# High and low activations side by side: one 512-column product for both in eleven projection stages, the second half moved by ScalarE

## The chip, the core and the metric

The kernel runs on one core of one Trainium2 chip. The metric is the device time of one execution in microseconds (us), as the median of several executions. TensorE (PE) multiplies and writes PSUM, VectorE (DVE) and ScalarE (ACT) work element by element, GpSimd (POOL) starts a side stream of weights and adds a few squares, and SyncE (SP) starts the main weight stream.

## What is computed

Two transformer layers and a pooling layer over 256 tokens of width 2048, in float32, batch 1. Cut to what matters here:

```python
proj = n @ w_in                       # layer 1: projections of the normalized input
h = x + concat([gla_out, nsa_out]) @ w_out
h = h + (silu(m @ w_gate) * (m @ w_up)) @ w_down        # m = rms_norm(h)
# layer 2 (even): query, key, value projections of tokens and of a context, two attentions, gate, output
q, kv, z = split(n2 @ ev_w_in);  kv_ctx = n_ctx @ ev_w_in[kv]
# layer 3 (odd): u, z = split(n3 @ od_w_in);  pooling of u over windows of 2, 4, 8, 16 tokens, gate, output
```

Nearly all the work is products of a 2048-wide activation with a weight matrix that is read once from memory.

## The kernel before, in words

**Precision in three products.** Weights and activations are each split into a high part, rounded to the fast 4-byte format of TensorE (`F32R`), and a low part, what is left. A product is the sum of three: high weight by high activation, high weight by low activation, low weight by high activation. `half_products` (L546 to L557) issues them for one tile of 128x128 weights, called a block here: L554, L555 and L556, each with 256 columns (the tokens), all added up in one PSUM region of 128x256.

**Steps and stages.** A step makes one output tile of 128 features by 256 tokens from 16 blocks (48 products), in two halves of 8 blocks. The table `STAGES` lists the stages and their numbers of steps: the projections of layer 1 (`last`, `conv`, `gout`, `nkv`, `nq`), its outputs (`outg`, `outn`), the feed-forward net in three chunks (`up0`, `down0`, `up1`, `down1`, `up2`, `up2b`, `down2`), layer 2 (`ev_kv`, `ev_q`, `ev_q2`, `ev_z`, `ev_out`) and the pooling layer (`od_u`, `od_z`, `pool`, `od_out`). In the up stages even steps are gate tiles and odd steps up tiles. `ev_kv` makes two output tiles per step, one of the tokens and one of the context.

**Who does what in step s.** SP loads the two weight halves of a step (512 KB each) into one of four slots of `raw` once `lo_ready` says that the slot's old content is used. ACT rounds them to `w_hi` (`hi`, L1038), for step s+1 while step s runs. DVE subtracts to get `w_lo` (`lo`, L1385), again for step s+1. PE runs step s into PSUM bank s mod 2. When step s is done (`halves_used`), DVE reads the bank: `scaled_read` (its product is L1564) multiplies by the row of 1/rms, `copy_read` (L1551) copies, `kv_read` (L1926) copies two tiles, and `up_read` (L1915) multiplies into `up_x`; after an odd up step `split_out` (L1859, L1863, L1865) multiplies gate and up tile and splits the result into `b_hi` and `b_lo`. Each read counts up `dve_read`, which frees the bank for step s+2 and lets ACT go on where it needs the result.

**Order of the work.** Each engine runs its own program in order; a wait holds up all that stands behind it on that engine. DVE's body of a step is: `lo` of the next step, the step's piece of a chain, one or more pieces of a side product with a second weight stream (`add_mod`, L1406), the wait for the end of the step, the read. ACT's body is: `hi` of the next step, its piece of the chain, and in up stages the `Silu` of a gate tile (`gate_silu_steps`, L1023), which waits for DVE's read of that tile. The chains (`l1_chain`, `ev_chain`, `pool_chain`) carry the attentions, the recurrence and the pooling, in slots, one per step, on PE, DVE and ACT; PE's piece follows its products of the same step.

**Memory.** `a_hi`, `a_lo`, `b_hi`, `b_lo` are four regions of 16 KB per partition, tile f of each being 256 columns.

Of the kernel before, what the change touches and what calls it, by code (L numbers as in the profile page):

```python
# [29 lines left out]
P = 128  # L30
T = 256
# [209 lines left out]
def build(nc, x, ctx_in, w_main, w_side, cols_in, cons_in, gla_masks_in, counts_in, gate_w2_in, cmp_w2_in, out):  # L241
    stack = ExitStack()
    with stack:
# [21 lines left out]
        a_hi = at("a_hi", A, [P, 16, T], F32R)  # L265
        a_lo = at("a_lo", A + 16 * K, [P, 16, T], F32R)
        b_hi = at("b_hi", B, [P, 16, T], F32R)
        b_lo = at("b_lo", B + 16 * K, [P, 16, T], F32R)
# [102 lines left out]
        e_prob_t = at("e_prob_t", A + 8 * K, [P, 2, 4, TT, P])  # L371
# [173 lines left out]
        def _(pe):  # L545
# [12 lines left out]

            def step(stage, i, k, act, kt=16, free=None, second=None, split=None):
# [4 lines left out]
                for c in range(2):  # L564
                    pe.wait_ge(lo_ready, i * 4 + (2 * s + c + 1))
                    nb = min(8, kt - 8 * c)
                    splits = split or [None, None]
                    mm = half_products(ps[:, par, 0:T], c, par, range(nb), *act, 8 * c, c == 0, c == 1, splits[0])
# [290 lines left out]
            for stage in ("conv", "gout", "nkv", "nq"):  # L859
                run(stage, (a_hi, a_lo), chain=chain)  # L860
# [118 lines left out]
            run("ev_kv", (b_hi, b_lo), second=(a_hi, a_lo), split=[("norm_lo", normed("ev", -1)), None], chain=chain)  # L979
            run("ev_q", (b_hi, b_lo), chain=chain)  # L980
            run("ev_q2", (b_hi, b_lo), chain=chain)
# [6 lines left out]
            run("od_u", (a_hi, a_lo), split=[("norm_lo", normed("od", -1))])  # L988
# [48 lines left out]
        def _(act):  # L1037
# [9 lines left out]
            def ahead(stage, first=0, extra=None, squared=None, of=None, chain=None):  # L1047
# [13 lines left out]
                def body(i, k):  # L1061
# [1159 lines left out]
```

## Time and profile before

| what | us |
|---|---|
| median of 3 executions | 2111.84 (2109.4 to 2112.32) |
| the profiled execution, own time | 2116.58 |
| its span, first to last instruction | 2114.7 |
| PE busy | 2053.2 (97%) |
| DVE busy | 1560.6 (74%) |
| ACT busy | 894.2 (42%) |
| mean granted TensorE clock | 0.979 of 2.4 GHz |

Busy time of PE is the union of its instructions, from the start of each to an end that is modelled, so that products which follow one another overlap in it. How fast PE goes is read from the distance of the starts of two products. The windows below are stages: each starts with the first product of a stage and ends with the first of the next.

### The profile page before, as it was taken

To read this page: it belongs to the slowest core of one execution; us is meant where nothing else is said; L and a number is where in the kernel's file an instruction comes from. 1 tells how busy PE (TensorE), PEld (TensorE's weight loads), DVE (VectorE), ACT (ScalarE), POOL (GpSimd) and SP (SyncE) were. 2 spreads that over 40 slices of the span, in tenths; PEclk is the share of its full clock that TensorE was granted. 3 is DMA by queue.
4 is the path that set the end of the run, shared out by engine and by line. 5 is a ranking of instruction groups with operands and counts; after the bars stand their busy time and mean duration, and the time that the engine had idled before them with its cause. 6 is when DMAs were issued, how large, how long until landed. Compare 5 with 4: busy or idle time off the path is not lost.

```text
span 2114.7 us, 41780 instructions
## 1 busy us (share of the span) xinstructions
PE 2053.2 (97%) x16266; PEld 1998.6 (95%) x16266; DVE 1560.6 (74%) x2056; ACT 894.2 (42%) x1178; POOL 171.4 (8%) x264
## 2 busy tenths in 40 slices
PE   7999999999999999999999998999999997999997
PEld 7999998999999999999999998998889996999997
DVE  6985667657777867777877877668887777677755
ACT  6543446554433333433333364236454444344442
POOL 0000000020000000000001111010000121000010
PEclk9999999999999999999999999999999998999998
DMA  6444452346666866666877865566546772558552
GB/s 227 165 157 137 172 187 102 118 172 208 230 231 217 274 246 231 226 230 222 272 251 265 298 213 176 178 223 219 194 165 214 267 274 101 197 198 277 192 189 99
DMA packets 119576, 434.43 MB, mean 205 GB/s; under 512 B 13216, under 2 KB 13600, under 8 KB 119216
## 3 DMA queue, kind: packets, MB, share of 16 engines
q1 hardware_dynamic: 90672, 328.11, 45.2%
q0 software_dynamic: 28800, 104.87, 14.2%
q8 instruction: 72, 1.18, 0.2%
q14 instruction: 32, 0.26, 0.0%
HBM read 430.83 MB, written 2.10 MB: 205 GB/s over the span
## 4 chain that ended last, share of the span: by engine, by line
PE 80%; DVE 11%; DMA 4%; ACT 2%; issue 2%; POOL 0%; POOLq 0%; ACTq 0%; SPq 0%; DVEq 0%
PE ps L554 24%; PE ps L556 23%; PE ps L555 23%; DVE w_lo L1390 4%; DMA side<-w_side 3%; DVE mod_sum L1406 2%; PE ps L624 2%; PE ps L629 1%; PE ps L953 1%; PE ps L963 1%; ACT w_hi L1045 1%; DMA raw<-w_main 1%; PE ps L668 1%; DVE sq L1462 0%; PE ps L635 0%
## 5 line engine op out<-in xcount | busy, mean ns | idle before, releaser
L1045 ACT ACTIVATE w_hi<-raw 128x1024 fp32r<-128x1024 f32 x610 | 631.7, 1055 | 624.9 <-PE ps L556 610.1
L554 PE MATMUL ps<-a_hi,w_hi 128*128 128x256 f32 x3024 | 867.0, 287 | 6.1 <-DVE a_lo L1472 4.1
L555 PE MATMUL ps<-a_lo,w_hi 128*128 128x256 f32 x3024 | 860.1, 284 | 0.0
L556 PE MATMUL ps<-a_hi,w_lo 128*128 128x256 f32 x3024 | 859.8, 284 | 0.0
L1390 DVE TENSOR_TENSOR w_lo<-raw,w_hi 128x1024 fp32r<-128x1024 f32 x610 | 734.3, 1245 | 107.2 <-ACT w_hi L1045 106.3
L554 PEld LDWEIGHTS ps<-a_hi,w_hi 128*128 128x128 f32 x3024 | 585.0, 193 | 11.8 <-issue 7.5
L555 PEld LDWEIGHTS ps<-a_lo,w_hi 128*128 128x128 f32 x3024 | 585.2, 194 | 1.0 <-issue 1.0
L556 PEld LDWEIGHTS ps<-a_hi,w_lo 128*128 128x128 f32 x3024 | 584.9, 193 | 0.0
L554 PE MATMUL ps<-b_hi,w_hi 128*128 128x256 f32 x1920 | 553.5, 288 | 5.5 <-DVE b_lo L1472 4.7
L555 PE MATMUL ps<-b_lo,w_hi 128*128 128x256 f32 x1920 | 546.4, 285 | 0.0
L556 PE MATMUL ps<-b_hi,w_lo 128*128 128x256 f32 x1920 | 546.4, 285 | 0.0
L554 PEld LDWEIGHTS ps<-b_hi,w_hi 128*128 128x128 f32 x1920 | 371.6, 194 | 8.3 <-issue 7.2
L555 PEld LDWEIGHTS ps<-b_lo,w_hi 128*128 128x128 f32 x1920 | 372.0, 194 | 1.5 <-issue 1.4
L556 PEld LDWEIGHTS ps<-b_hi,w_lo 128*128 128x128 f32 x1920 | 371.6, 194 | 0.0
L1406 DVE SCALAR_TENSOR_TENSOR mod_sum<-side,csil,mod_sum 128x1024 f32<-128x1024 f32 x240 | 302.2, 1280 | 14.7 <-DMA side<-w_side 11.1
L479 POOL DMA_DIRECT2D side<-w_side x200 | 108.9, 544 | 1479.2 <-DVE mod_sum L1406 976.5
L1023 ACT ACTIVATE sg<-up_x 128x256 f32<-128x256 f32 x44 | 18.4, 418 | 257.9 <-DVE up_x L1915 257.9
L1915 DVE TENSOR_TENSOR up_x<-ps,rstd 128x256 f32<-128x256 f32 x88 | 37.1, 421 | 45.9 <-PE ps L556 45.7
L1564 DVE TENSOR_TENSOR pr<-ps,rstd 128x256 f32<-128x256 f32 x29 | 12.3, 423 | 69.8 <-PE ps L556 69.8
L520 POOL TENSOR_TENSOR sq_sum<-sq_sum,sq_tile 128x256 f32<-128x256 f32 x45 | 42.8, 951 | 189.5 <-ACT sq_tile L1059 189.5
L1823 DVE TENSOR_TENSOR res<-ps,res 128x256 f32 (+1 forms) x48 | 20.3, 423 | 35.3 <-PE ps L556 35.3
L624 PEld LDWEIGHTS ps<-cons,mod_sum 128*128 128x128 f32 x256 | 35.7, 224 | 8.1 <-DVE mod_sum L1406 8.0
(304 smaller groups left out, 1268.7 us busy)
## 6 DMA issues: line engine op xcount, KB each, us to landing
raw<-w_main SPq DMA_DIRECT2D x610, 512.0 KB, 4.2
side<-w_side POOLq DMA_DIRECT2D x200, 512.0 KB, 4.5
x_tok<-x_in SPq DMA_DIRECT2D x4, 512.0 KB, 7.2
ctx_tok<-ctx_tok SPq DMA_DIRECT2D x1, 2048.0 KB, 11.0
y_out<-o_tok SPq DMA_DIRECT2D x4, 512.0 KB, 2.8
table<-counts_tab SPq DMA_DIRECT2D x1, 512.0 KB, 12.0
cons<-cons_in SPq DMA_DIRECT2D x1, 478.0 KB, 10.8
table<-masks_in SPq DMA_DIRECT2D x1, 448.0 KB, 10.6
```

The costliest lines, as they stand in the source:

```text
L479: pool.dma_start(side[:, n % 2, :], src).then_inc(side_full[n % 2], 16)
L520: pool.tensor_tensor(sq_sum[:, :], sq_sum[:, :], sq_tile[:, k % 2, :], ALU.add)\
L554: pe.matmul(out_ap, wh, act_hi[:, kt, :], start=first and n == 0, stop=False)
L555: pe.matmul(out_ap, wh, act_lo[:, kt, :], start=False, stop=False)
L556: mm = pe.matmul(out_ap, wl, act_hi[:, kt, :], start=False, stop=last and n == len(blocks) - 1)
L624: mm = pe.matmul(ps[:, MOD_BANK.get(stage, 7), vecs * t + c:vecs * t + c + 1], mod_sum[:, c, t * P:(t + 1) * P], ones[:, 0:1], start=True, ...
L629: return pe.transpose(ps[0:ncols, bank, at_col:at_col + rows], src_ap, ident[base:base + rows, base:base + rows])
L668: mm = pe.matmul(ps[:, 7, 32 * kv:32 * kv + 2 * N_CMP], side[:, c % 2, b * P:(b + 1) * P], n_x[:, kv, j, :], start=j == 0, stop=j == CMP_W ...
L1045: act.activation(w_hi[:, slot, :], raw[:, slot, :], ACT.Copy).then_inc(hi_ready, 1)
L1390: dve.tensor_tensor(w_lo[:, slot, :], raw[:, slot, :], w_hi[:, slot, :].bitcast(F32), ALU.subtract)\
L1406: ins = dve.scalar_tensor_tensor(out=mod_sum[:, c, :], in0=side[:, n % 2, :], scalar=value, in1=mod_sum[:, c, :], op0=ALU.mult, op1=ALU.add)
L1915: dve.tensor_tensor(up_x[:, k % 2:k % 2 + 1, :], psum_tile(bank), rstd_row, ALU.mult)\
```

## The change

The two 16-tile regions of high and low activations become one tensor of 16 tiles by 2 by 256, so that the high and the low part of a tile adjoin in memory. In the stages listed in `JOINT` a block is two products: high weight by 512 columns (high and low activation at once, into a whole PSUM bank), and low weight by 256 columns into the bank's first half. The bank's two halves have then to be added. ACT moves the second half to the place of the result (`low_half`), and DVE adds the first half to it, and multiplies afterwards where it multiplied before. All other stages (`last`, `conv`, `outg`, `outn`, `down0` to `down2`, `ev_z`, `ev_out`, `od_z`, `pool`, `od_out`) keep three products of 256 columns.

```diff
+JOINT = ("gout", "nkv", "nq", "up0", "up1", "up2", "up2b", "ev_kv", "ev_q", "ev_q2", "od_u")
...
-        a_hi = at("a_hi", A, [P, 16, T], F32R)
-        a_lo = at("a_lo", A + 16 * K, [P, 16, T], F32R)
...
+        a_act = at("a_act", A, [P, 16, 2, T], F32R)
+        b_act = at("b_act", B, [P, 16, 2, T], F32R)
+        a_hi, a_lo = a_act[:, :, 0, :], a_act[:, :, 1, :]
+        b_hi, b_lo = b_act[:, :, 0, :], b_act[:, :, 1, :]
...
+            def joint_products(bank, c, par, act, first, last, split=None):
...
+                slot = 2 * par + c
+                for b in range(8):
+                    wh, wl = w_hi[:, slot, b * P:(b + 1) * P], w_lo[:, slot, b * P:(b + 1) * P]
+                    kt = 8 * c + b
...
+                    pe.matmul(ps[:, bank, :], wh, act[:, kt, :, :], start=first and b == 0, stop=False)
+                    mm = pe.matmul(ps[:, bank, 0:T], wl, act[:, kt, 0, :], start=False, stop=last and b == 7)
+                return mm
...
             def extra(i, k):
-                if k % 2:
-                    return
                 s = FIRST[stage] + k
...
-                act.wait_ge(dve_read, i * 2 + (dve_reads(stage) + k + 1))
                 act.wait_ge(S("gate_y"), i + (silus + k // 2 + 1))
+                if k % 2 == 0:
+                    return
+                act.wait_ge(dve_read, i * 2 + (dve_reads(stage) + k))
                 act.activation(sg[:, 0, :], up_x[:, 0, :], ACT.Silu).then_inc(silu_ready, 1)
...
+            def low_half(stage, i, k, dst):
+
+                s = FIRST[stage] + k
+                act.wait_ge(halves_used, i * 4 + (2 * s + 2))
+                act.wait_ge(dve_read, i * 2 + (dve_reads(stage) + k))
+                for n, tile in enumerate(dst(k)):
+                    ins = act.activation(tile, ps[:, 2 * n + s % 2, T:2 * T], ACT.Copy)
+                ins.then_inc(S("low_out"), 1)
...
                     if extra is not None:
                         extra(i, k)
+                    if low is not None:
+                        low_half(stage, i, k, low)
...
+            def scaled_sum_read(stage, t0):
+                def read(i, k, bank):
+                    dve.wait_ge(S("low_out"), low_outs(stage, k))
+                    y = pr[:, t0 + k:t0 + k + 1, :]
+                    then(dve.tensor_tensor(y, psum_tile(bank), y, ALU.add))
+                    dve.tensor_tensor(y, y, rstd_row, ALU.mult).then_inc(dve_read, 1)
+                return read
...
-                        dve.tensor_tensor(up_x[:, k % 2:k % 2 + 1, :], psum_tile(bank), rstd_row, ALU.mult)\
-                           .then_inc(dve_read, 1)
+                        y = up_x[:, k % 2:k % 2 + 1, :]
+                        dve.wait_ge(S("low_out"), low_outs(name, k))
+                        then(dve.tensor_tensor(y, psum_tile(bank), y, ALU.add))
+                        dve.tensor_tensor(y, y, rstd_row, ALU.mult).then_inc(dve_read, 1)
```

`sum_read` does the same without the multiplication for `ev_q`, `ev_q2` and `od_u`, and `kv_read` adds two tiles. `then` makes the next instruction of DVE wait for this one. One scratch tensor of the attention (`e_prob_t`) moves to another place in the same region.

How the instructions stand, as the built programs list them (the second list of each pair has the line numbers of the changed file; a wait in brackets names its semaphores):

TensorE, in `ev_q` where one step ends, the attention scores of the slot follow (two products of 512 columns) and the next step begins, first before, then after (`w_hi`, `w_lo` are the weights, `b_act` is the joined activation tensor):

```order
L554 MATMUL ps<-b_hi,w_hi 128x256
L555 MATMUL ps<-b_lo,w_hi 128x256
L556 MATMUL ps<-b_hi,w_lo 128x256
L963 MATMUL ps<-pr 128x512 [waits e_rope]
L963 MATMUL ps<-pr 128x512
L554 MATMUL ps<-b_hi,w_hi 128x256 [waits lo_ready,dve_read]
L555 MATMUL ps<-b_lo,w_hi 128x256
L556 MATMUL ps<-b_hi,w_lo 128x256
```

```order
L575 MATMUL ps<-b_act,w_hi 128x512
L576 MATMUL ps<-b_act,w_lo 128x256
L990 MATMUL ps<-pr 128x512 [waits e_rope]
L990 MATMUL ps<-pr 128x512
L575 MATMUL ps<-b_act,w_hi 128x512 [waits lo_ready,dve_read]
L576 MATMUL ps<-b_act,w_lo 128x256
```

A block is two products instead of three, the 512 columns stand in one instruction, and the places of the attention products and of the waits are the same.

ScalarE, the loop of `up0`, an even and an odd step (`w_hi<-raw` rounds a weight half of the next step, `sg<-up_x` is the Silu, `up_x<-ps` moves the second half of the bank), first before, then after:

```order
L1045 ACTIVATE w_hi<-raw 128x1024 [waits halves_used]
L1044 REGISTER_ALU [waits raw_full1]
L1045 ACTIVATE w_hi<-raw 128x1024 [waits halves_used]
L1021 ISA
L1022 REGISTER_ALU [waits dve_read]
L1023 ACTIVATE sg<-up_x 128x256 [waits gate_y]
L1044 REGISTER_ALU [waits raw_full2]
L1045 ACTIVATE w_hi<-raw 128x1024 [waits halves_used]
L1044 REGISTER_ALU [waits raw_full3]
L1045 ACTIVATE w_hi<-raw 128x1024 [waits halves_used]
```

```order
L1072 ACTIVATE w_hi<-raw 128x1024 [waits halves_used]
L1046 REGISTER_ALU
L1077 REGISTER_ALU [waits gate_y]
L1078 ISA [waits halves_used]
L1080 ACTIVATE up_x<-ps 128x256 [waits dve_read]
L1071 REGISTER_ALU [waits raw_full2]
L1072 ACTIVATE w_hi<-raw 128x1024 [waits halves_used]
L1072 ACTIVATE w_hi<-raw 128x1024 [waits halves_used,raw_full3]
L1049 REGISTER_ALU [waits gate_y]
L1050 ACTIVATE sg<-up_x 128x256 [waits dve_read]
L1077 REGISTER_ALU
L1080 ACTIVATE up_x<-ps 128x256 [waits dve_read,halves_used]
```

The Silu moved from the even step, ahead of the rounding of the next weights, to the odd step, behind it; at the end of both steps there now stands a wait for PE and a move out of PSUM.

VectorE, around the end of a step of `nq` with attention work (first before, then after; `pr` holds the result, `low_out` counts ACT's moves):

```order
L1800 TENSOR_TENSOR prob_117<-prob_117,at_coef 128x512
L1564 TENSOR_TENSOR pr<-ps,rstd 128x256 [waits halves_used]
L1390 TENSOR_TENSOR w_lo<-raw,w_hi 128x1024 [waits hi_ready] x2
L1749 TENSOR_TENSOR ps<-ps,cons 128x256 [waits at_sc]
L1750 TENSOR_REDUCE at_max<-ps 128x2 [waits dve_link]
```

```order
L1855 TENSOR_TENSOR prob_115<-prob_115,at_coef 128x512
L1613 TENSOR_TENSOR pr<-ps,pr 128x256 [waits low_out,halves_used]
L1614 TENSOR_TENSOR pr<-pr,rstd 128x256 [waits dve_link]
L1435 TENSOR_TENSOR w_lo<-raw,w_hi 128x1024 [waits hi_ready] x2
L1804 TENSOR_TENSOR ps<-ps,cons 128x256 [waits at_sc]
L1805 TENSOR_REDUCE at_max<-ps 128x2 [waits dve_link]
```

The read waits for ACT as well as for PE, and is an addition and a multiplication.

## Rows read from the trace of the kernel before

**Rows 1.** The page: busy time, share of the span and instructions of each engine.

```profile
PE 2053.2 (97%) x16266; PEld 1998.6 (95%) x16266; DVE 1560.6 (74%) x2056; ACT 894.2 (42%) x1178; POOL 171.4 (8%) x264
```

**Rows 2.** The page: the chain that ended last, by engine.

```profile
PE 80%; DVE 11%; DMA 4%; ACT 2%; issue 2%; POOL 0%; POOLq 0%; ACTq 0%; SPq 0%; DVEq 0%
```

**Rows 3.** Windows nq, up0, up2, ev_q, ev_q2: length, busy by engine, clock, DMA.

```profile
292.31:360.73 68.42, 66.47 (x508) 61.74 (x507) 51.88 (x107) 36.28 (x74) 0.00 (x0) 1.00 0.39 134
475.75:666.16 190.41, 189.19 (x1575) 188.67 (x1573) 146.51 (x184) 77.29 (x89) 10.69 (x17) 1.00 0.65 223
1059.86:1135.94 76.08, 74.66 (x593) 74.45 (x594) 58.16 (x71) 26.20 (x30) 8.76 (x16) 0.95 0.79 268
1395.17:1464.94 69.77, 69.14 (x501) 61.80 (x500) 56.61 (x77) 35.05 (x50) 8.45 (x16) 1.00 0.69 241
1464.94:1551.62 86.68, 86.68 (x578) 75.04 (x578) 73.43 (x115) 39.53 (x71) 8.45 (x16) 1.00 0.55 194
```

**Rows 4.** Timeline of PE in up0, clock 1.00: start us, length us, instruction.

```profile
563.10 0.28 PE L554 MATMUL ps<-a_hi,w_hi 128*128 128x256 f32 x1
563.22 0.28 PE L555 MATMUL ps<-a_lo,w_hi 128*128 128x256 f32 x1
563.34 0.28 PE L556 MATMUL ps<-a_hi,w_lo 128*128 128x256 f32 x1
563.46 0.28 PE L554 MATMUL ps<-a_hi,w_hi 128*128 128x256 f32 x1
```

**Rows 5.** Timeline of PE early in up1, clock 0.5.

```profile
771.33 0.41 PE L554 MATMUL ps<-a_hi,w_hi 128*128 128x256 f32 x1
771.55 0.41 PE L555 MATMUL ps<-a_lo,w_hi 128*128 128x256 f32 x1
771.76 0.41 PE L556 MATMUL ps<-a_hi,w_lo 128*128 128x256 f32 x1
```

**Rows 6.** Timeline of PE in ev_q: attention products in full 4-byte precision, merged.

```profile
1458.91 1.89 PE L953 MATMUL ps<-e_prob_t,pr 128*128 128x256 f32 x8
1460.64 1.88 PE L963 MATMUL ps<-pr 128*128 128x512 f32 x4
1462.36 0.38 PE L629 MATMUL ps<-cons,e_prob 128*128 128x128 f32 x2
```

**Rows 7.** Timeline of DVE, two steps of up0; in brackets the idle time before.

```profile
563.66 0.42 DVE L1915 TENSOR_TENSOR up_x<-ps,rstd 128x256 f32<-128x256 f32 x1 [0.98 <-PE ps L556]
565.60 2.36 DVE L1390 TENSOR_TENSOR w_lo<-raw,w_hi 128x1024 fp32r<-128x1024 f32 x2 [1.51 <-ACT w_hi L1045]
567.87 2.48 DVE L1406 SCALAR_TENSOR_TENSOR mod_sum<-side,csil,mod_sum 128x1024 f32<-128x1024 f32 x2
570.26 0.42 DVE L1915 TENSOR_TENSOR up_x<-ps,rstd 128x256 f32<-128x256 f32 x1
570.72 0.42 DVE L1859 TENSOR_TENSOR gated<-up_x,sg 128x256 f32<-128x256 f32 x1
571.17 0.29 DVE L1863 CAST b_hi<-gated 128x256 fp32r<-128x256 f32 x1
571.50 0.42 DVE L1865 TENSOR_TENSOR b_lo<-gated,b_hi 128x256 fp32r<-128x256 f32 x1
571.85 2.35 DVE L1390 TENSOR_TENSOR w_lo<-raw,w_hi 128x1024 fp32r<-128x1024 f32 x2
```

**Rows 8.** Timeline of ACT in the same two steps.

```profile
564.20 0.42 ACT L1023 ACTIVATE sg<-up_x 128x256 f32<-128x256 f32 x1 [5.24 <-DVE up_x L1915]
564.52 3.08 ACT L1045 ACTIVATE w_hi<-raw 128x1024 fp32r<-128x1024 f32 x3
569.42 1.06 ACT L1045 ACTIVATE w_hi<-raw 128x1024 fp32r<-128x1024 f32 x1 [1.82 <-PE ps L556]
```

**Rows 9.** Line L1364 of ACT (od_z), a tile out of PSUM: ns min/median/max.

```profile
L1364 ACT ACTIVATE z_act<-ps x16: 383/383/387, 1890.1 to 1976.5; 128x256 f32<-128x256 f32 x16
```

**Rows 10.** Waits in nq: who waited for whom, us in total, times, longest.

```profile
DVE w_lo L1390 <- ACT w_hi L1045: 5.6, 4, 2.1
...
PE ps L787 <- ACT pt_second L1226: 1.4, 1, 1.4
```

More of the change, by code:

```diff
@@ L858, in _ @@
             run("last", (a_hi, a_lo), split=[("x_lo", 0)], chain=chain)
-            for stage in ("conv", "gout", "nkv", "nq"):
-                run(stage, (a_hi, a_lo), chain=chain)
+            run("conv", (a_hi, a_lo), chain=chain)
+            for stage in ("gout", "nkv", "nq"):
+                run(stage, a_act, chain=chain)
             pe.wait_ge(S("g_out"), 4)
@@ L978, in _ @@
             pe.wait_ge(S("ctx_lo"), 8)
-            run("ev_kv", (b_hi, b_lo), second=(a_hi, a_lo), split=[("norm_lo", normed("ev", -1)), None], chain=chain)
-            run("ev_q", (b_hi, b_lo), chain=chain)
-            run("ev_q2", (b_hi, b_lo), chain=chain)
+            run("ev_kv", b_act, second=a_act, split=[("norm_lo", normed("ev", -1)), None], chain=chain)
+            run("ev_q", b_act, chain=chain)
+            run("ev_q2", b_act, chain=chain)
             run_z("ev_z", 0, (b_hi, b_lo), chain=chain)
@@ L1045, in hi, with ahead @@
                     act.activation(w_hi[:, slot, :], raw[:, slot, :], ACT.Copy).then_inc(hi_ready, 1)
-            def ahead(stage, first=0, extra=None, squared=None, of=None, chain=None):
+            def low_half(stage, i, k, dst):
[5 more added lines that the diff above has]
+                ins.then_inc(S("low_out"), 1)
+            def ahead(stage, first=0, extra=None, squared=None, of=None, chain=None, low=None):
                 base = dve_reads(stage)
@@ L1252, in _ @@
             chain = l1_chain()
-            for stage in ("last", "conv", "gout", "nkv", "nq", "outg", "outn"):
+            for stage in ("last", "conv"):
+                ahead(stage, chain=chain)
+            ahead("gout", chain=chain, low=lambda k: [pr[:, GOUT + k, :]])
+            ahead("nkv", chain=chain, low=lambda k: [pr[:, NKC + k, :]])
+            ahead("nq", chain=chain, low=lambda k: [pr[:, NQ + k, :]])
+            for stage in ("outg", "outn"):
                 ahead(stage, chain=chain)
@@ L1340, in _ @@
             chain = ev_chain()
-            ahead("ev_kv", chain=chain)
-            ahead("ev_q", chain=chain)
-            ahead("ev_q2", chain=chain)
+            ahead("ev_kv", chain=chain, low=lambda k: [pr[:, k, :], pr[:, k + 8, :]])
+            ahead("ev_q", chain=chain, low=lambda k: [pr[:, 16 + k, :]])
+            ahead("ev_q2", chain=chain, low=lambda k: [pr[:, 24 + k, :]])
             ahead("ev_z", extra=z_silu_steps(act, "ev_z", 0), chain=chain)
@@ L1366, in _ @@
             chain = pool_chain()
-            ahead("od_u", chain=chain)
+            ahead("od_u", chain=chain, low=lambda k: [pr[:, k, :]])
             act.activation(warm[:, :], ident[:, 0:2], ACT.Silu)
@@ L2017, in _ @@
             reading("ev_kv", kv_read, chain=chain)
-            reading("ev_q", copy_read(pr, 16), chain=chain)
-            reading("ev_q2", copy_read(pr, 24), chain=chain)
+            reading("ev_q", sum_read("ev_q", 16), chain=chain)
+            reading("ev_q2", sum_read("ev_q2", 24), chain=chain)
             def z_read(done, k0, dst):
@@ L2071, in _ @@
             chain = pool_chain()
-            reading("od_u", copy_read(pr), chain=chain)
+            reading("od_u", sum_read("od_u", 0), chain=chain)
             reading("od_z", None, chain=chain)
```

45 lines of the change are left out of this document (30 added, 15 removed).

## The prediction, made before the changed kernel ran

> **What bounds the kernel now.** I read the page first. PE is busy for 97% of the span, DVE for 74%, ACT for 42% [rows 1], and the chain that ended last lies on PE for 80% and on DVE for 11% [rows 2]. So PE is the engine to look at, with DVE as the one to watch. Busy time does not tell how fast PE goes, because products overlap; the timeline does. In `up0` the products start 0.12 us apart, at a granted clock of 1.00 (2.4 GHz) [rows 3, 4]. At the lower level (1.2 GHz) they start 0.213 us apart, which is 256 columns at one column per cycle and nothing more [rows 5]. One column per cycle at 2.4 GHz would be 106.7 ns, so at the full clock each product costs 13.3 ns beyond its columns. That remainder, paid once per product, is what the change can reach. The windows by stage then show where DVE could take over: it is busy for 146.5 of 190.4 us in `up0`, but for 51.9 of 68.4 in `nq`, 56.6 of 69.8 in `ev_q` and 73.4 of 86.7 in `ev_q2` [rows 3].
>
> **What the change does to PE.** A block before is three products at 120 ns, 360 ns. After, it is one of 512 columns and one of 256. The second stays at 120 ns. The trace has no 512-column product in the fast 4-byte format, so I bound it. Below: its 512 columns at 2.4 GHz take 213.3 ns, and the nearest rows say what comes on top at least. The full-precision products pass their columns at half the pace, eight of 256 columns in 1.73 us (0.216 each) and four of 512 in 1.72 us (0.430 each) [rows 6]; that is 213.3 and 426.7 plus some 3 ns, with twice the columns bringing no more on top. So the lower end is about 216 ns. Above: if the 13.3 ns come in proportion to the columns, it is two times 120, 240 ns. I take 226.7 ns, 213.3 and the same 13.3 once, since in rows 6 what comes on top belongs to the product and not to the column. A block then takes 346.7 ns, 13.3 less.
>
> The number of blocks: `gout` 8 steps, `nkv` 12, `nq` 8, the four up stages 32, 32, 12 and 12, `ev_kv` 8 with two tiles each, `ev_q` and `ev_q2` 8 each, `od_u` 16. That is 164 output tiles of 16 blocks, 2624 blocks. Times 13.3 ns: **35.0 us less** on PE. At the low clock the remainder is not there [rows 5], and such stretches exist (0.95 granted in `up2`, [rows 3]); I take 1 us off for them. Bounds: 0 (240 ns) and 63 us (216 ns).
>
> **What it does at the end of a step.** ACT gets 164 moves of 128x256 out of PSUM (`ev_kv` two per step), 0.383 us each by the like move of `od_z` [rows 9], 63 us in all on an engine busy for 42%. DVE gets an addition of 0.42 us per tile where it multiplies afterwards (`gout`, `nkv`, `nq`, up: 116 tiles, 49 us); elsewhere a copy becomes an addition of the same 0.42 us. Neither is on PE, so the question is only whether DVE's next weight residues (`w_lo`) come late. I walk through two steps of `up0`. The last product of a step ends at 563.34 + 0.28 = 563.62 [rows 4]; call this E. Before, DVE reads at E+0.04 [rows 7]; ACT's Silu follows at 564.20, and only then come the roundings of the next weights [rows 8], so that DVE's `w_lo` waits 1.51 us and starts at E+1.98 [rows 7]. After, ACT moves the second half from E+0.04 to E+0.42, rounds the first weight half from about E+0.36 (its instructions overlap by some 0.1, [rows 8]) to E+1.4; DVE adds at E+0.46, multiplies until E+1.35, and starts `w_lo` at E+1.45, **half a microsecond earlier** than before, because the Silu no longer stands ahead of the weights. Two `w_lo` and two side products later (2.3 and 2.4 us) DVE is at E+6.2. The odd step ends at E' = E+5.55, so DVE reads it 0.65 late (before: 570.26 against E + 5.76 = 569.38, 0.88 late): addition and multiplication 0.9, the three instructions of `split_out` 1.13 [rows 7], `w_lo` from E'+2.7 to E'+5.0. The next step ends at E'+5.55. PE needs the first half of that `w_lo` by then and has it at E'+3.9. So in `up0` and `up1` nothing is late, and the same holds in `up2` and `up2b`, where 16 side products fall on 12 steps: 0.67 more per pair of steps, 0.8 us, against the 0.55 left over per pair and a lateness of over 1 us that `w_lo` can take. `ev_kv` has twice the PE time per step, and `od_u` no side products.
>
> The stages with much attention work are tighter. There ACT could round the first half of the next weights in the middle of a step, and DVE start `w_lo` at about E+0.46; now the move stands first, and `w_lo` starts at E+1.45. So DVE's piece of the chain starts 1.0 us later, against 0.2 us that PE gains per step. Where PE already waits for that piece, or DVE for ACT's weights, as in `nq` (1.4 us once, 5.6 us in four waits, [rows 10]), the difference of 0.8 us is lost: I count the five steps of `nq` with attention heads in full, 4 us. In `ev_q` DVE is the late one (busy for 56.6 of 69.8 us and mostly idle for other reasons than PE, [rows 3]); ACT's move is then done before DVE comes to the read, and I count 2 us for five steps. Sum **6 us**; bounds 0, and 19 us if all 24 steps of `nq`, `ev_q` and `ev_q2` lose 0.8. `gout` and `nkv` have a step of about 8 us and I cost them at nothing; their cover is the rest of that step.
>
> Edits at nothing: the joined tensor (every tile is still 256 adjoining columns), the moved scratch tensor, the PSUM halves (that part of the banks was unused). DMA: the weights are asked for sooner by the 4% that an up step gets shorter; the engines' share is 0.65 in `up0` and 0.79 in `up2` [rows 3], so that stays covered.
>
> Sum: -35 + 1 + 6 = **-28 us**. The profiled execution has an own time of 2116.6 us (2114.7 of span), so 2088.6 on that basis; it lies 4.7 us above the median of 2111.8, from which I predict **2084 us**.
>
> **The rivals.**
>
> *A 512-column product costs its columns and next to nothing else* (216 ns). For it: rows 6, where the remainder is 3 ns. Against it: 256-column products of the fast format don't keep to that, at 120 ns [rows 4]. A block is then 336 ns, 24 less: 63 - 1 - 6 = 56 us less, **2056 us**; an up step takes 5.38 us, and DVE's 10.1 us for a pair (5.7 and 4.4 in the walk above) still fit into 10.8. The Trainium skill has this rule (TensorE: Matmul & The Clock Gate, section Back-to-back issue gap): columns over 2.4 GHz plus 2.5 ns, 215.8 ns here. By that rule the products before should start 109.2 ns apart, and the trace has 120, so it holds here for full precision alone.
>
> *Part of the remainder grows with the columns*: 233 ns, midway. A block gains 6.7 ns, 17 us in all, less 6: **2101 us**.
>
> *The feeding of the activations is the limit* (slower). The place is the read of the moving columns: if the fast format simply gets 256 columns per 120 ns, a 512-column product takes 240, the block stays at 360 ns, and what is left is the price at the ends of the steps: **2118 us**, up to 2131 if all 24 steps lose. It decides from about 238 ns per 512-column product on, where 2624 gains of 2.3 ns equal the 6 us. For it: the remainder shows only at the higher clock, as a limit of supply would [rows 4, 5]. Against it: a fixed cost per product that the slower columns hide would look the same. The Trainium skill (SBUF — State Buffer, section A bandwidth-pool intuition that's wrong) gives this path some 614 GB/s, worked out there for 2-byte data; were it a cap for 4-byte data too, 512 columns would take 427 ns. The trace disagrees: 128 rows of 256 columns of 4 bytes in 120 ns are 1092 GB/s, so the figure is no cap here.
>
> That the change does not do what it says is excluded by the order of the instructions: 512 columns stand in one product, and the second half's move in each step.
>
> **How the numbers follow.** Chances: my forecast 0.48, columns alone 0.22, midway 0.12, feeding 0.18. The forecast's own range is 2078 (nothing lost at the ends) to 2097 (19 us lost). The range for 8 in 10 has to reach to both sides: 2054, past the middle of the first rival, to 2118, the middle of the last; the halves beyond make about 0.17. A measurement of this kernel can tell about 0.2% from no change, 4.2 us: faster is below 2107.6, slower above 2116.0. Faster: 0.48 + 0.22 + 0.11 = 0.81. Same: 0.01 of midway and 0.05 of feeding, 0.06. Slower: 0.13.
>
> **What would show it.** In the timeline of `up0` the start of a 256-column product should follow that of the 512-column one by 0.227 us (0.216, 0.233 and 0.240 for the rivals), and the next block after 0.12. The window of `up0` should shrink by some 7 us, from 190.4, with DVE idle before `w_lo` for less than now. `nq` and `ev_q` should stay within 2 us of 68.4 and 69.8. If the step of `up0` is PE's blocks plus more than 0.2 us, my walk through DVE and ACT is wrong; if the 512-column product is not at 0.227, the first term is.

## The result, and the profile after

The change takes **2100.95 us** (median of 4 executions, 2099.75 to 2104.01) against 2112.08 us for the kernel before on the same chip (4 executions, 2109.4 to 2114.12). The ratio is 0.9949, with a 95% interval of 0.9930 to 0.9967: some 11 us faster where 28 were forecast. A second measurement of the unaltered change gave 0.9948 (0.9930 to 0.9967).

The page after: busy time, share of the span and instructions of each engine. It answers to [rows 1].

```profile
PE 2031.3 (97%) x13642; PEld 1851.5 (88%) x13642; DVE 1613.6 (77%) x2172; ACT 935.0 (44%) x1342; POOL 169.4 (8%) x264
```

2624 products are gone, and DVE and ACT have 53 and 41 us more to do, but PE's busy time fell by only 22 us. Windows of `nq`, `up0`, `up1`, `up2`, `up2b`, `ev_q` and `ev_q2` after, columns as in [rows 3], and below them `up2b` of before (`up1` of before was 193.29 us long, the rest is in [rows 3]):

```profile
291.23:364.42 73.19, 67.49 (x380) 55.60 (x379) 56.62 (x117) 39.32 (x83) 0.00 (x0) 0.98 0.36 121
479.42:665.59 186.17, 185.53 (x1063) 161.22 (x1061) 160.54 (x216) 85.89 (x121) 9.78 (x17) 1.00 0.66 228
765.37:951.41 186.04, 185.30 (x1058) 162.29 (x1058) 155.54 (x209) 79.55 (x112) 8.44 (x16) 0.98 0.65 226
1050.08:1127.32 77.24, 73.51 (x401) 63.75 (x402) 62.80 (x83) 30.31 (x42) 8.45 (x16) 0.94 0.77 270
1127.32:1204.89 77.57, 74.43 (x401) 64.44 (x402) 62.80 (x83) 32.01 (x44) 8.45 (x16) 0.94 0.79 269
1386.83:1454.77 67.94, 67.58 (x372) 54.52 (x372) 56.68 (x78) 37.94 (x60) 8.44 (x16) 1.00 0.73 247
1454.77:1540.53 85.76, 85.76 (x451) 68.20 (x450) 73.87 (x115) 41.68 (x79) 8.44 (x16) 1.00 0.57 197
...
1135.94:1211.26 75.32, 73.41 (x593) 73.20 (x594) 58.07 (x71) 27.95 (x32) 8.75 (x16) 0.97 0.80 275
```

Read as differences: `up0` -4.2, `up1` -7.3, `ev_q` -1.8, `ev_q2` -0.9, but `nq` **+4.8**, `up2` +1.2 and `up2b` +2.3.

The column of the granted clock explains a part of this. PE ran at two levels, 2.4 and 1.2 GHz, and the column is the mean. `nq` had 1.00 before [rows 3] and has 0.98 now: 3.4 us at 1.2 GHz, from 348.2 on, 1.5 us after the end of a wait of PE of 1.9 us. `up2` and `up2b` together had 12.9 us at 1.2 GHz before and have 18.3 now (by the clock's records in the trace; roughly, the length times twice what the column lacks of 1.00). A 256-column product starts after 0.213 us at that level and after 0.120 at the other [rows 4, 5], so a microsecond there loses some 0.44 us: an estimate from those rows, 1.5 us more lost in `nq` and 2.4 in `up2` and `up2b`.

`up0` and `up1` are the same program text on the same tensors, so the first thing to look at is why one won almost twice as much. The timeline of PE, in `up0` and then in `up1`, both at the full clock; it answers to [rows 4]:

```profile
499.72 0.40 PE L575 MATMUL ps<-a_act,w_hi 128*128 128x512 f32 x1
499.95 0.28 PE L576 MATMUL ps<-a_act,w_lo 128*128 128x256 f32 x1
500.07 0.40 PE L575 MATMUL ps<-a_act,w_hi 128*128 128x512 f32 x1
500.31 0.28 PE L576 MATMUL ps<-a_act,w_lo 128*128 128x256 f32 x1
...
501.49 0.40 PE L575 MATMUL ps<-a_act,w_hi 128*128 128x512 f32 x1
...
800.14 0.40 PE L575 MATMUL ps<-a_act,w_hi 128*128 128x512 f32 x1
800.37 0.28 PE L576 MATMUL ps<-a_act,w_lo 128*128 128x256 f32 x1
800.49 0.39 PE L575 MATMUL ps<-a_act,w_hi 128*128 128x512 f32 x1
...
801.18 0.39 PE L575 MATMUL ps<-a_act,w_hi 128*128 128x512 f32 x1
```

Five blocks of `up0` take 1.77 us, three of `up1` 1.04. Over all undisturbed blocks of a stage the mean is **353.3 ns in `up0`** (509 blocks) and **346.7 ns in `up1`** (501), with nothing between. These are means over two or three blocks: in `up0` single blocks take 361, 349 and 350 ns in turn, in `up1` 350 and 343. I call the two means the settled lengths of a block; PE keeps the one it has for up to hundreds of blocks. Both stages have PE without a wait for whole steps (5.65 and 5.55 us, 16 blocks each). Over all stages of the change the mean of the 2468 blocks that no wait, no attention product and no lower clock touched is 350.9 ns.

What `nq` waits for (who waited for whom, us in total, times, longest):

```profile
DVE pr L1613 <- ACT pr L1080: 16.7, 7, 4.3
...
PE ps L868 <- DVE k_cmp L1789: 1.9, 1, 1.9
PE ps L813 <- ACT pt_second L1264: 1.9, 1, 1.9
...
PE ps L841 <- ACT prob L1246: 1.0, 1, 1.0
PE ps L826 <- DVE q_rs L1860: 0.9, 1, 0.9
```

PE waits 5.7 us, against 1.9 before (1.4 in [rows 10] and 0.5 for `q_rs`). It waits for pieces of the attention, not for weights. With 1.5 us for the lower clock and 0.9 won by its blocks, that accounts for 4.4 of the 4.8 us. DVE stands 16.7 us before its read, for ACT's move (L1080). ACT and DVE at the end of such a step of `nq`:

```profile
326.89 0.63 ACT L1276 ACTIVATE n_qsq<-pr 128x512 f32<-128x512 f32 x1
327.41 0.38 ACT L1080 ACTIVATE pr<-ps 128x256 f32<-128x256 f32 x1
327.67 2.01 ACT L1072 ACTIVATE w_hi<-raw 128x1024 fp32r<-128x1024 f32 x2
...
327.89 0.42 DVE L1613 TENSOR_TENSOR pr<-ps,pr 128x256 f32<-128x256 f32 x1 [2.12 <-ACT pr L1080]
328.35 0.42 DVE L1614 TENSOR_TENSOR pr<-pr,rstd 128x256 f32<-128x256 f32 x1
328.77 2.36 DVE L1435 TENSOR_TENSOR w_lo<-raw,w_hi 128x1024 fp32r<-128x1024 f32 x2
```

The move stands behind the attention's exponentials and `n_qsq` on ACT. In the same step before, DVE had read its tile during that time, and began `w_lo` 1.09 us after ACT had begun the weights. Now it begins 1.36 us after ACT begins the move, 0.27 later. One step earlier, where ACT is free, the same 1.36 us (move at 318.21, `w_lo` at 319.57) stand against 0.34 from DVE's read to `w_lo` before (317.63, 317.97): 1.0 later. DVE's next attention piece, behind `w_lo`, is late by as much.

### The profile page after: what moved, and what is told of

It is laid out like the page before. It is cut to its first block, busy times and chain, and to the rows that moved or that the text cites. A ratio compares the mean times of both kernels' runs of the same rounds, so it can differ in the third digit from the quotient of the medians.

```text
span 2102.0 us, 37206 instructions
## 1 busy us (share of the span) xinstructions
PE 2031.3 (97%) x13642; PEld 1851.5 (88%) x13642; DVE 1613.6 (77%) x2172; ACT 935.0 (44%) x1342; POOL 169.4 (8%) x264
## 4 chain that ended last, share of the span: by engine, by line
PE 82%; DVE 11%; DMA 3%; issue 2%; ACT 1%; POOL 0%; POOLq 0%; SPq 0%; DVEq 0%; ACTq 0%
PE ps L575 25%; PE ps L576 13%; PE ps L562 11%; PE ps L564 11%; PE ps L563 11%; DVE w_lo L1435 4%; DMA side<-w_side 2%; PE ps L650 2%; PE ps L655 1%; PE ps L980 1%; DVE mod_sum L1451 1%; PE ps L990 1%; DMA raw<-w_main 1%; PE ps L694 1%; PE ps L661 0%
## 5 line engine op out<-in xcount | busy, mean ns | idle before, releaser
L575 PE MATMUL ps<-a_act,w_hi 128*128 128x512 f32 x2240 | 803.9, 403 | 6.3 <-DVE a_act L1517 4.1
L576 PE MATMUL ps<-a_act,w_lo 128*128 128x256 f32 x2240 | 630.4, 281 | 0.0
L575 PEld LDWEIGHTS ps<-a_act,w_hi 128*128 128x128 f32 x2240 | 425.2, 190 | 114.8 <-issue 6.9
L562 PE MATMUL ps<-b_act,w_hi 128*128 128x256 f32 x1536 | 439.6, 286 | 0.7 <-DVE w_lo L1435 0.7
L563 PE MATMUL ps<-b_act,w_hi 128*128 128x256 f32 x1536 | 436.9, 284 | 0.0
L564 PE MATMUL ps<-b_act,w_lo 128*128 128x256 f32 x1536 | 436.8, 284 | 0.0
L576 PEld LDWEIGHTS ps<-a_act,w_lo 128*128 128x128 f32 x2240 | 427.0, 191 | 1.0 <-issue 1.0
L562 PEld LDWEIGHTS ps<-b_act,w_hi 128*128 128x128 f32 x1536 | 296.5, 193 | 1.0 <-issue 0.8
L563 PEld LDWEIGHTS ps<-b_act,w_hi 128*128 128x128 f32 x1536 | 296.5, 193 | 0.0
L564 PEld LDWEIGHTS ps<-b_act,w_lo 128*128 128x128 f32 x1536 | 296.1, 193 | 0.0
L562 PE MATMUL ps<-a_act,w_hi 128*128 128x256 f32 x784 | 223.4, 285 | 0.6 <-DVE w_lo L1435 0.6
L563 PE MATMUL ps<-a_act,w_hi 128*128 128x256 f32 x784 | 222.6, 284 | 0.0
L564 PE MATMUL ps<-a_act,w_lo 128*128 128x256 f32 x784 | 222.6, 284 | 0.0
L1080 ACT ACTIVATE up_x<-ps 128x256 f32<-128x256 f32 x88 | 33.7, 383 | 291.5 <-PE ps L576 291.5
L562 PEld LDWEIGHTS ps<-a_act,w_hi 128*128 128x128 f32 x784 | 151.3, 193 | 1.9 <-DVE w_lo L1435 1.0
L563 PEld LDWEIGHTS ps<-a_act,w_hi 128*128 128x128 f32 x784 | 151.3, 193 | 0.0
L564 PEld LDWEIGHTS ps<-a_act,w_lo 128*128 128x128 f32 x784 | 151.3, 193 | 0.0
L575 PE MATMUL ps<-b_act,w_hi 128*128 128x512 f32 x384 | 142.7, 413 | 4.6 <-DVE b_act L1517 4.6
```

The source lines that it names most:

```text
L562: pe.matmul(out_ap, wh, act_hi[:, kt, :], start=first and n == 0, stop=False)
L563: pe.matmul(out_ap, wh, act_lo[:, kt, :], start=False, stop=False)
L564: mm = pe.matmul(out_ap, wl, act_hi[:, kt, :], start=False, stop=last and n == len(blocks) - 1)
L575: pe.matmul(ps[:, bank, :], wh, act[:, kt, :, :], start=first and b == 0, stop=False)
L576: mm = pe.matmul(ps[:, bank, 0:T], wl, act[:, kt, 0, :], start=False, stop=last and b == 7)
L1080: ins = act.activation(tile, ps[:, 2 * n + s % 2, T:2 * T], ACT.Copy)
```

## Experiments

The table gives each run's time, its ratio to the kernel before on the same chip, and the length of five stages in its profile (us). Single stages vary between profiles: `down0`, which no run changes, lay between 98.8 and 103.6, with 3.4 to 11.4 us of it at 1.2 GHz. Each profile is one execution.

| run | median | ratio (95%) | nq | up0 | up1 | up2 | up2b |
|---|---|---|---|---|---|---|---|
| before | 2112.08 | 1 | 68.4 | 190.4 | 193.3 | 76.1 | 75.3 |
| the change | 2100.95 | 0.9949 (0.9930-0.9967) | 73.2 | 186.2 | 186.0 | 77.2 | 77.6 |
| e8, the change again | 2099.80 | 0.9948 (0.9930-0.9967) | 73.1 | 186.4 | 189.2 | 76.0 | 75.5 |
| e4, products alone | 2092.30 | 0.9910 (0.9880-0.9939) | 68.1 | 184.1 | 190.1 | 74.2 | 75.3 |
| e3, step ends alone | 2116.43 | 1.0019 (1.0004-1.0035) | 74.8 | 189.3 | 191.9 | 76.0 | 75.3 |
| e1, grouped 8 and 8 | 2100.63 | 0.9940 (0.9922-0.9959) | 73.0 | 185.4 | 185.4 | 74.9 | 76.8 |
| e6, in pairs | 2096.30 | 0.9933 (0.9915-0.9951) | 73.0 | 184.7 | 184.6 | 73.0 | 75.4 |
| e5, nq by DVE alone | 2097.98 | 0.9942 (0.9925-0.9958) | 71.0 | 186.6 | 186.1 | 76.5 | 73.7 |
| e7, half side products | 2098.00 | 0.9933 (0.9909-0.9956) | 73.2 | 186.2 | 186.2 | 74.7 | 74.5 |
| e2, without nq, up2, up2b | 2091.94 | 0.9908 (0.9877-0.9939) | 69.5 | 186.2 | 189.0 | 74.4 | 73.9 |
| e9, e2 in pairs | 2089.72 | 0.9883 (0.9867-0.9900) | 69.5 | 184.2 | 185.4 | 77.0 | 74.5 |
| e10, pairs, without nq | 2094.97 | 0.9903 (0.9879-0.9928) | 71.0 | 184.6 | 185.2 | 75.8 | 76.6 |

**The products and the step ends apart.** e4 keeps the 512-column products and gives ACT and DVE the program of before:

```diff
-ins = act.activation(tile, ps[:, 2 * n + s % 2, T:2 * T], ACT.Copy)
-then(dve.tensor_tensor(y, psum_tile(bank), y, ALU.add))
-dve.tensor_tensor(y, y, rstd_row, ALU.mult)
+dve.tensor_tensor(y, psum_tile(bank), rstd_row, ALU.mult)
```

> The 512-column products of the change without its step ends: nobody reads the second half, so that the product of high weights and low activations is left out of the result in the eleven stages; reads and ScalarE's order are those of before. Prices the products alone. The forecast took 35 us less for them with 1 us back: 2078. Theory A, the mean block is 351 ns, some 9 us of 2624 blocks' 13.3 ns lost to the longer of two settled lengths: 24 us less, 2088. Theory B, the blocks gain 13.3 ns wherever nothing is late, and what was missing in the change was lateness of VectorE: 2078.

Measured: 0.9910, 21.4 us below the kernel before by the medians, 13 to 25 by the interval. Theory A: the blocks bring some 20 us and not 35. In this run `up1` was the stage with 353.3 ns and `up0`, from its third step on, the one with 346.7.

e3 does the reverse:

```diff
-pe.matmul(ps[:, bank, :], wh, act[:, kt, :, :], ...)
+pe.matmul(ps[:, bank, 0:T], wh, act[:, kt, 0, :], ...)
+pe.matmul(ps[:, bank, T:2 * T], wh, act[:, kt, 1, :], ...)
```

> The step ends of the change (ScalarE moves the second half, VectorE adds it) with three products of 256 columns a block; only the first block of a step keeps the 512-column product, 164 of 2624. Prices the step ends alone. The forecast took 6 us for them: 2117. Theory A, from the stages of the change with the gain of the blocks taken off: nq +5.8, up2 +2.9, up2b +3.5, the rest nothing, 12 us: 2123. Theory B, the ends cost nothing and nq, up2 and up2b lost by lower clock and chance: 2110 to 2112.

Measured: 1.0019 (1.0004 to 1.0035), 2.7 us above, between the theories and below the forecast's 6; 164 joined blocks give some 2 us of it back. In the stages it is clearer: `nq` +6.4, of which PE's waits make 3.1 (5.0 us against 1.9) and 6.8 us at 1.2 GHz some 3.0, and `up2` and `up2b` not a bit longer. So theory A is right for `nq` and wrong for `up2`: there the step ends alone cost next to nothing. Products and ends together would make 21.4 less 2.7, 19 us, and the change gets 11 to 12. With these intervals that difference is not shown by the times. What the profiles show is one place where both meet: PE waits 3.7 us for the side products of `up2` and `up2b` with the products alone, 3.7 with the ends alone, and 5.9 with both (below).

**What a 512-column product costs.** e1 puts the eight long products of a half step first, then the eight short ones:

```diff
-for b in range(8):
-    pe.matmul(512 columns, wh b);  pe.matmul(256 columns, wl b)
+for b in range(8): pe.matmul(512 columns, wh b)
+for b in range(8): pe.matmul(256 columns, wl b)
```

> All eight high-weight products (512 columns) of a half step come first, then its eight low-weight products (256 columns); step ends as in the change. The trace of the change shows two settled lengths of a block, 346.7 ns (up1) and 353.3 ns (up0), each kept for many steps. Theory A, the length belongs to the alternation of long and short products: grouped, the long ones start at one spacing, 226.7 ns or less, and the short ones 120 ns apart, in every stage; up0 is then below 182.9 us and the total at or below 2094 us. Theory B, a 512-column product costs about 235 ns by itself (part of the remainder grows with its columns): the long ones start 230 to 240 ns apart in every stage, and the total stays within 3 us of 2101.

The distances between starts in one half step of `up0` of e1, in ns, from the trace's records (the same numbers, within 2 ns, come in the other half steps looked at, of `up0`, `up1` and `nkv`):

```
long :  234 236 228 232 231 227 227 226
short:  113 119 120 120 120 120 120 120
```

After five of them, long products run at **226.7 ns**, the forecast's 213.3 + 13.3, and short ones at 120. But the first five long products after short ones each take longer, by 7, 9, 1, 5 and 4 ns, and of these 28 ns the first two short ones give back 8. So neither theory: the product by itself costs what theory A says, and it is the change from short to long products that adds. Per block 349.2 ns, so the time is that of the change.

e6 halves the number of such changes:

```diff
-long b, short b, long b+1, short b+1
+long b, short b, short b+1, long b+1
```

> Blocks in pairs: long, short, short, long (512, 256, 256, 512 columns), so that a long product follows a short one once in two blocks instead of in each. Theory A, the extra 6.7 ns of the longer settled length belong to the change from short to long products: at most half of it is left, the mean block falls from 351 to 347 to 349 ns, and the total is 4 to 9 us below the change, 2092 to 2097. Theory B, they belong to the long product: mean block 351, total within 3 us of 2101.

Measured: 2096.3 us, 3.5 us below e8 on the same chip, a little under the 4 to 9 of theory A and with intervals that overlap. The trace is clear: `up0` and `up1` have the same step, 5.57 us, 348.3 ns a block, in all undisturbed steps. There is one length now, 1.6 ns above the short one: theory A as to the blocks. PE in `up0` of e6, two products a line:

```profile
519.76 0.63 PE L591 MATMUL ps<-a_act,w_hi 128*128 128x512 f32 x2
520.23 0.39 PE L594 MATMUL ps<-a_act,w_lo 128*128 128x256 f32 x2
520.46 0.62 PE L591 MATMUL ps<-a_act,w_hi 128*128 128x512 f32 x2
520.92 0.40 PE L594 MATMUL ps<-a_act,w_lo 128*128 128x256 f32 x2
521.16 0.63 PE L591 MATMUL ps<-a_act,w_hi 128*128 128x512 f32 x2
```

Two pairs in 1.40 us.

**What chooses between the two lengths.** e8 is the change unaltered.

> The change once more, unaltered, for a second profile. Theory A, the two lengths of a block (346.7 and 353.3 ns) are set by where the products start again after an interruption, not by the stage: stages that wait for other engines beforehand (up0, up1, up2, od_u) come out with the other length in some cases, while nkv, where PE is never late, repeats its pattern of both lengths. Theory B, the length belongs to the stage (its banks and addresses): up0 353.3 and up1 346.7 again. Time within 3 us of 2101 by both.

PE in `up1` of e8, at the place shown above for the first profile:

```profile
799.93 0.40 PE L575 MATMUL ps<-a_act,w_hi 128*128 128x512 f32 x1
800.17 0.28 PE L576 MATMUL ps<-a_act,w_lo 128*128 128x256 f32 x1
800.29 0.40 PE L575 MATMUL ps<-a_act,w_hi 128*128 128x512 f32 x1
...
801.00 0.40 PE L575 MATMUL ps<-a_act,w_hi 128*128 128x512 f32 x1
```

Three blocks now take 1.07 us and not 1.04, and `up1` 189.2 us and not 186.0: the same program, 353.3 instead of 346.7 ns. The steps of `nkv`, where PE is never late, have the same row of short and long lengths, step by step, in both profiles. Nor does the chip: on the chip of e8, e5 and e7 had 346.7 in `up1`. So theory A: the stage does not choose. The places at which a length changes into the other are interruptions, as this one in `up2` of the first profile, 353.3 before it and 346.7 after it up to the end of the stage (twice, in `up2` of e8 and in `ev_kv` of e5, the profile shows no wait there, but a block of 358 or 355 ns):

```profile
1091.73 0.28 PE L576 MATMUL ps<-a_act,w_lo 128*128 128x256 f32 x1
1092.51 0.49 PE L575 MATMUL ps<-a_act,w_hi 128*128 128x512 f32 x1 [0.50 <-DVE w_lo L1435]
```

What in PE remembers the interruption stays open; nothing was run that would show it.

**The step ends of nq.** e2 takes `nq`, `up2` and `up2b` out of the change:

```diff
-JOINT = (... "nkv", "nq", "up0", "up1", "up2", "up2b", "ev_kv" ...)
+JOINT = (... "nkv", "up0", "up1", "ev_kv" ...)
```

> The change in all its stages but nq, up2 and up2b, which go back to three products of 256 columns and one read. Theory A, what these three stages lost is lost at their own step ends and stage ends: nq returns to 68.4 us, up2 to 76.1 and up2b to 75.3, from 73.2, 77.2 and 77.6, and the total is 8 us below the change, 2093. Theory B, the losses only show there and would come elsewhere (attention pieces that are late in nq are waited for in outg, side products of up2 in the next stage): less than 3 us come back, 2098 to 2101.

Measured: 2091.94 us, 0.9908, 9 us below the change: theory A as to the time. `nq` falls to 69.5, without a stretch at 1.2 GHz, and nothing turns up later. `up2` and `up2b` fall to 74.4 and 73.9, below the 76.1 and 75.3 of the kernel before, which has the same instructions there: they had 6.4 us at 1.2 GHz, against 12.9 before and 18.3 in the change. So 5.2 of the 6.6 us that these two stages fell by are the clock. e5 keeps `nq` in the change, but has DVE take both halves:

```diff
-dve.wait_ge(S("low_out"), low_outs(stage, k))
+then(dve.tensor_copy(y, ps[:, bank:bank + 1, T:2 * T]))
 then(dve.tensor_tensor(y, psum_tile(bank), y, ALU.add))
```

> The change, but in nq VectorE takes both halves itself (a copy of the second half, the addition, the multiplication) and ScalarE moves nothing there. Theory A, nq lost because ScalarE's move stands behind the attention's exponentials and VectorE waits for it (16.7 us of waits in nq) before it can make the weight residues: without the wait nq falls from 73.2 to 70 us or less although VectorE has 8 times 0.42 us more to do, and the total falls by 3 us or more, to 2098. Theory B, it is the amount of VectorE's work at the step end that costs: nq stays at 73 or rises, by up to 3 us.

`nq` 71.0 us, 2.2 below the change. It looks as if these went with the wait for ACT's move, but PE's waits in `nq` of e5 say otherwise:

```profile
PE ps L897 <- DVE k_cmp L1834: 2.1, 1, 2.1
PE ps L842 <- ACT pt_second L1300: 1.6, 1, 1.6
PE ps L870 <- ACT prob L1282: 0.9, 1, 0.9
PE ps L855 <- DVE q_rs L1905: 0.7, 1, 0.7
```

They are 5.3 us, against 5.7 in the change. What has gone is the stretch at 1.2 GHz: the window of `nq` had the clock at 1.00 in e5, the first line here. The second is `nq` of e10 (below), which runs the program of before there; PE waits 2.8 us, and such a stretch came all the same:

```profile
290.80:361.80 71.00, 65.73 (x380) 54.55 (x379) 59.52 (x125) 37.34 (x75) 0.00 (x0) 1.00 0.39 125
...
290.60:361.60 71.00, 68.16 (x508) 63.26 (x507) 52.83 (x109) 37.48 (x75) 0.00 (x0) 0.98 0.40 128
```

So some 1.5 of the 2.2 us are the clock, and PE's waits fell by only 0.4. In length neither theory's number came. Nor does e5 part the wait for ACT from DVE's own work: in both kernels `w_lo`, and the attention piece behind it, start later than before the change, in e5 because DVE makes three instructions first (317.88 to 319.14, 1.26 us). The stretch at 1.2 GHz goes with the step ends, but not strictly: the six profiles in which ACT makes the move in `nq` all have one (e3 one of 6.8 us), and of the six others only e10. The total (3.0 us below the change, 1.8 below e8) is within the spread and settles nothing.

**up2 and up2b.** Their waits in the change, then in the kernel before (L1406 and L624 there), for both stages together:

```profile
DVE mod_sum L1451 <- DMA side<-w_side: 10.1, 9, 2.0
...
PE ps L650 <- DVE mod_sum L1451: 5.9, 2, 3.2
...
PE ps L575 <- DVE w_lo L1435: 1.0, 2, 0.5
```

```profile
PE ps L624 <- DVE mod_sum L1406: 3.3, 2, 1.9
DVE mod_sum L1406 <- DMA side<-w_side: 2.3, 5, 1.2
```

At the end of each of these stages PE sums the side products (L650), and waits for the last of them. e7 makes the side products of the two stages on half of their columns.

> The change with the side products of up2 and up2b made on half of their columns (but for the first of each stage): half of the columns of that sum are left out. Theory A, up2 and up2b lost because VectorE's side products end these stages and the added work at the step ends makes them later: PE's waits for them (5.9 us in the change, 3.3 before) fall under 1.5 us and up2 and up2b are at 73 us each or less. Theory B, ScalarE's move or the weight residues are what is late there: PE's waits for side products go, but up2 and up2b stay above 75.

Measured: `up2` and `up2b` 74.7 and 74.5, 1.0 to 3.1 us shorter than in the two profiles of the change (with 12.7 us at 1.2 GHz, against 18.3 and 15.0), yet PE still waits 4.3 us and DVE now waits longer for the loads:

```profile
DVE mod_sum L1488 <- DMA side<-w_side: 18.9, 9, 2.6
...
PE ps L679 <- DVE mod_sum L1488: 4.3, 2, 2.3
```

Neither theory: half of DVE's work on these products less takes 1.6 us off PE's wait, and DVE waits for loads instead. The side stream has two buffers. POOL asks for the next half only when DVE has used one, and it lands 4.8 us later (median over `up2` of the change):

```profile
DMA to landing us min/median/max: 3.9/4.8/6.1
```

A DVE that has fallen behind can therefore make up little: where it hurries, it waits for a load. The waits for loads in all runs fit this: 8.2 to 10.4 us wherever these stages have the added step ends at whole width (the change, e1, e3, e5, e6, e8, e10), and 0.6 to 2.3 wherever they have not (before, e2, e4, e9). PE pays for it (5.1 to 6.5 us in the change, e5, e6, e8 and e10, 4.7 in e1) when its blocks are shorter as well; in e3, with the longer blocks, it waits 3.7, as in e4. That it is the loads, and not the added instructions alone, that make DVE late at the end of the stage is argued from these waits; no run gave the stream a third buffer, which would show it.

**The version that beats both.** e9 is e2 in pairs, e10 the same with `up2` and `up2b` taken in again.

> Long, short, short, long in all stages of the change but nq, up2 and up2b, which have three products of 256 columns and one read as before the change: the two gains found so far together. Theory A, they are independent: the run with these three stages taken out stood 20 us below the kernel before, and its 2112 blocks win another 2.7 ns each, 5 us: 25 us below the kernel before, 2087, with up0 and up1 at 184.6 us and nq at 68.4 to 69.5. Theory B, one takes the place of the other: 20 us below, 2092.

Measured: 2089.72 us, 0.9883 (0.9867 to 0.9900), 23.5 us below the kernel before, and 11 below the change by the medians, 14 by the ratios. Its windows of `up0` and `up1`, one length in both:

```profile
471.68:655.86 184.18, 183.46 (x1062) 160.35 (x1061) 160.07 (x216) 85.76 (x121) 9.78 (x17) 1.00 0.72 231
758.62:944.02 185.40, 184.68 (x1057) 161.26 (x1058) 155.53 (x209) 79.62 (x112) 8.45 (x16) 0.99 0.70 226
```

That is near theory A's 25; against e2 alone (20) the intervals overlap.

> As the run before in this list, but up2 and up2b keep the 512-column products too, so that only nq is taken out. Theory A, in up2 and up2b the products' gain (some 2 us each) goes into waits for the side products: the sum of the two stages stays within 1.5 us of that with three products, and the total within 2 us. Theory B, they gain: 3 to 4 us less than the run before.

Measured: 2094.97 us (0.9903), 5 us above e9 with overlapping intervals. `up2` and `up2b` together take 152.4 us, against 151.5 in e9, with PE's waits for side products at 6.5 us, against 3.6: theory A for the stages, and theory B is out. The 5 us in the total are more than A allows. `nq`, the same program in both, is 1.5 us of it: the 3.4 us at 1.2 GHz shown above, which e9 did not have. Over the whole profile e10 had 96.8 us at 1.2 GHz and e9 84.3, which at 0.44 us each is 5.5 us. So the difference is one of the clock, as far as one profile of each tells; why it was lower in e10 is not shown.

## Why the prediction was wrong, by its own steps

**PE's gain: the step that failed.** "I take 226.7 ns, 213.3 and the same 13.3 once [...] 35.0 us less on PE." The reasoning that what comes on top belongs to the product was right as far as it went: long products in a row do start 226.7 ns apart (e1), and in `up1` a block took the 346.7 ns of the forecast and the stage won 7.3 us. What failed is that the price of a product was taken to be free of its neighbour. Rows 4 to 6 show products beside others of their own size only. In alternation a block settles at a mean of 346.7 or 353.3 ns; the means of the two profiles are 350.9 and 351.8, a gain of 9 or 8 ns and not 13.3. Times the 2470 blocks that nothing disturbed that is 22 and 20 us, and e4 measured 21.4. The 154 others, 6%, stood in interruptions or at the lower clock: 2 us at the forecast's price, where 1 was allowed.

**The clock.** The forecast took 1 us off for blocks that stand at 1.2 GHz anyway and put nothing for a change of the clock. In the first profile of the change `nq`, `up2` and `up2b` spent 8.8 us more at 1.2 GHz than before, some 3.9 us lost.

**The step ends.** Forecast 6 us, 4 of them in `nq` and 2 in `ev_q`. `nq` lost 4.8 us net of its own gain of 0.9, so 5.7: 3.8 of waits, 1.5 of lower clock, 0.4 open. The place was right, and so was the 1.0 us by which `w_lo` starts later where ACT is free. But what PE then misses is the attention piece behind `w_lo` and not the weights, and it need not be ACT's move: in e5 three instructions of DVE do the same. `ev_q` lost nothing (its 1.8 us are the gain of its blocks). `gout`, `nkv`, `ev_kv` and `od_u` at nothing was right: each won what its blocks gained.

**up2 and up2b: the second step that failed.** "The same holds in `up2` and `up2b`, where 16 side products fall on 12 steps." By its own numbers 0.8 us against 0.55 left over make DVE 0.25 us later per pair of steps, 1.5 in the six pairs of a stage. The walk held that against the lateness that `w_lo` can take, but at the end of the stage PE waits for the last side product, and there a late DVE is paid for. It also left out that each side product needs a load that is asked for only when the buffer is free; "that stays covered" looked at the share of the DMA engines alone. Their blocks should have won some 3 us together; instead the two stages took 154.8 and 151.5 us in the two profiles, against 151.4. PE's waits grew by 3.6 and 2.8 us, to 6.9 and 6.1 with those for `w_lo`, and ate the gain of the blocks; the lower clock took another 2.4 and 0.9. The walk itself was good where it was made, in `up0`:

```profile
565.37 0.38 ACT L1080 ACTIVATE up_x<-ps 128x256 f32<-128x256 f32 x1 [3.27 <-PE ps L576]
...
565.86 0.42 DVE L1972 TENSOR_TENSOR up_x<-ps,up_x 128x256 f32<-128x256 f32 x1 [1.33 <-ACT up_x L1080]
566.32 0.42 DVE L1973 TENSOR_TENSOR up_x<-up_x,rstd 128x256 f32<-128x256 f32 x1
566.73 2.36 DVE L1435 TENSOR_TENSOR w_lo<-raw,w_hi 128x1024 fp32r<-128x1024 f32 x2
```

With E at 0.04 before the move, `w_lo` starts at E+1.40 (forecast E+1.45), and DVE's waits for ACT's weights in `up0` fell from 25.0 to 0.9 us.

**The sum.** In the first profile: -22 for the blocks, 5.3 for `nq` (3.8 of waits, 1.5 of clock) and 6.0 for `up2` and `up2b` (3.6 and 2.4) make -11. The medians differ by 11 us and the two profiled spans by 12.7. In the second profile the same terms make -11 again (-20, 5.4 and 3.7); there the medians differ by 12 us, but the spans by 16.8. Some 2.5 of that is less time at 1.2 GHz in the other stages, the rest is open.

**The rivals.** "Part of the remainder grows with the columns" gave 2101 us, the time that came, by a mechanism that e1 refutes: in a row the long product has the same remainder as the short one. That it met the time is luck, and so is that the time lies in the stated range of 2054 to 2118: the forecast's own steps gave 2078 to 2097. "Columns alone" (216 ns) is out: the smallest steady distance is 226.7 ns, so the rule of the Trainium skill (TensorE: Matmul & The Clock Gate, section Back-to-back issue gap), 215.8 ns for 512 columns, does not hold for this format here, at either width (120 and 226.7 ns). "Feeding" (240 ns) is out as well. Chances that gave 0.48 to a single price left too little to a price that depends on what runs before.

## What to carry to other kernels

The price of a product is that of the sequence it stands in: where a change mixes sizes that never stood side by side in the trace, the sum needs a range for the mixture, and a sequence with fewer changes of size (here long, short, short, long) is a cheap thing to try. Before work is added to an engine that is late in a stage, look at what its next step waits for: here a stream with two buffers and a 4.8 us load left it little room to catch up. Before a stage's length is put down to an edit, the granted clock of its window should be read: here a few microseconds at 1.2 GHz were as large as the effects looked for. A change over many stages is best made stage by stage: without the three stages that could not use it, this one won 20 us instead of 11 (some of that by a higher clock in `up2` and `up2b`).

## Unexpected in the hardware

Two products of fixed size in alternation settle at one of two mean periods, 346.7 and 353.3 ns at the full clock, the second as 361, 349 and 350 ns in turn. An interruption can turn one into the other, the same program shows either in the same stage, and a stage keeps it for up to 500 blocks. After eight 256-column products the first five of 512 columns take 28 ns more in sum than those that follow, and after eight of 512 columns the first two of 256 take 8 ns less. Of the twelve runs' profiles, the seven with some 3 to 7 us of `nq` at 1.2 GHz all have it after a wait of PE (0.9 us in e10, 1.6 to 2.1 in the others), but such waits also occur without it (2.1 us in e5).
